# Local softmax turns and the last gate one place later, up weights in two loads, w_q high parts behind the second norm, and two of three gate-step tiles unsplit

## What was changed

In the first batch TensorE's fillers move one place back: nothing stands before the first merge, and the two softmax transposes, the values and the Gram matrix follow one place later each. ScalarE's last sigmoid gate goes from before the batch to behind the copies of its first merge, and VectorE's own mask moves with the Gram matrix. w_up is loaded as two halves, the local attention's first, with a wait for the second half before its use. ScalarE makes the first two high parts of w_q behind the second norm and the gate row, and between the halves of h2; VectorE's low parts follow. In the gate steps 22 tiles of 64 to 95 are unsplit (those not divisible by three) where 16 were (the odd ones).

```diff
@@ -47,7 +47,7 @@
 HOT_SETS = 2
 SQ_RING = 4
 G_STEPS = P // 4
-NATIVE = list(range(3, 47, 2)) + list(range(65, 97, 2))
+NATIVE = list(range(3, 47, 2)) + [n for n in range(64, 96) if n % 3]
 BIG = 1.0e30
 LOWEST = -3.0e38
 BATCHES = [(0, 1, 2), (3, 4, 5), (6, 7)]
@@ -516,9 +516,11 @@
             for p in range(10, 14):
                 late_pair(p)
             sp.wait_ge(vt_mm, TILES)
+            up_rows = a["w_up"].rearrange("(s k p) n -> p s k n", s=2, p=P)
+            sp.dma_start(w_up[:, 1], up_rows[:, 1]).then_inc(up_in, 16)
             sp.wait_ge(gram_mm, TILES)
             sp.wait_ge(kq_mm, 1)
-            sp.dma_start(w_up[:], a["w_up"].rearrange("(s k p) n -> p s k n", s=2, p=P)).then_inc(up_in, 16)
+            sp.dma_start(w_up[:, 0], up_rows[:, 0]).then_inc(masks_in, 16)
             late_pair(14)
             late_pair(15)
             sp.wait_ge(gmo_done, 1)
@@ -885,7 +887,7 @@
 
 
             between = {
-                0: [lambda: swa_turn(0), lambda: swa_turn(1), swa_values, own_gram, None],
+                0: [None, lambda: swa_turn(0), lambda: swa_turn(1), swa_values, own_gram],
                 3: [lambda: scan_kv(0), lambda: scan_wS(1), lambda: scan_kv(1), lambda: scan_wS(2), lambda: scan_kv(2)],
                 6: [lambda: scan_wS(3), lambda: scan_kv(3), lambda: scan_wS(4), lambda: scan_kv(4), lambda: scan_wS(5)],
             }
@@ -898,7 +900,8 @@
                 pe.wait_ge(invT_in, 64)
                 for w, t in enumerate(tiles):
                     each_head(2 * w, lambda h, o: mul(o, L[t][:, h], XT[t][:, h])).then_inc(lv_s, 1)
-                fill[0]()
+                if fill[0] is not None:
+                    fill[0]()
                 pe.wait_ge(inv_in, 64)
                 for w, t in enumerate(tiles):
                     pe.wait_ge(vb_done, t + 1)
@@ -919,8 +922,7 @@
                     pe.wait_ge(kb_ready, 2 * t + 1)
                     each_head(2 * w, lambda h, o: mul(o, XT[t][:, h], vb[w][:, h]))
                     each_head(2 * w + 1, lambda h, o: mul(o, kbe[w][:, h], XT[t][:, h])).then_inc(fin_mm, 1)
-                if fill[4] is not None:
-                    fill[4]()
+                fill[4]()
             scan_kv(5)
 
 
@@ -944,6 +946,7 @@
             pe.wait_ge(on_done, 1)
             each_head(1, lambda h, o: pe.transpose(o, o1[:, h], ident)).then_inc(ot_mm, 1)
             pe.wait_ge(ot_copied, 1)
+            pe.wait_ge(masks_in, 48)
             for half in range(2):
                 up(oT, 0, half, 4 + half).then_inc(ydn_mm, 1)
             for half in range(2):
@@ -1295,7 +1298,10 @@
                 act.wait_ge(row_mm, r + 1)
                 row = gate2row[:].rearrange("p (a n) -> p a n", a=2) if r else gate1row
                 act.activation(row, two(2 + 2 * r).rearrange("p (a n) -> p a n", a=2), ACT.Copy).then_inc(row_copied, 1)
-            between = {0: [lambda: swa_turned(0), lambda: swa_turned(1), swa_out, own_decay, None],
+            def last_gate():
+                act.preload_act_table_set("sigmoid_and_others")
+                branch_gate(3)
+            between = {0: [last_gate, lambda: swa_turned(0), lambda: swa_turned(1), swa_out, own_decay],
                        }
             act.preload_act_table_set("natural_log_exp_and_others")
             q_norm()
@@ -1303,8 +1309,6 @@
             branch_gate(2)
             act.preload_act_table_set("natural_log_exp_and_others")
             swa_exp()
-            act.preload_act_table_set("sigmoid_and_others")
-            branch_gate(3)
             for tiles in BATCHES:
                 fill = between.get(tiles[0], [None] * 5)
 
@@ -1368,8 +1372,9 @@
                 me.mark(act.activation(rs2, ss2[:, 1:2], ACT.Ln, scale=1.0 / D, bias=rs2))
                 me.wait()
                 act.activation(rs2, rs2, ACT.Exp, scale=-0.5).then_inc(rs2_ready, 1)
-            row_norm(x2, x2sq, 0, [lambda: query_weights_high(0), lambda: query_weights_high(1)])
+            row_norm(x2, x2sq, 0)
             row_out(1)
+            query_weights_high(0)
             act.wait_ge(cmod_ready, 1)
             for i, half in enumerate((1, 0)):
                 act.wait_ge(h2_mm, i + 1)
@@ -1380,6 +1385,8 @@
                 ks = slice(4 * half, 4 * half + 4)
                 act.wait_ge(h2_copied, 2 * i + 1)
                 act.activation(h2hi[:, ks], h2T[:, ks], ACT.Copy).then_inc(h2_copied, 1)
+                if i == 0:
+                    query_weights_high(1)
             for i in range(2, DC):
                 query_weights_high(i)
 
@@ -1719,7 +1726,7 @@
                 return x[r0:r0 + w, :, r0 + w:r0 + 2 * w]
 
             between = {
-                0: [swa_norm, lambda: late_ada(1), lambda: late_ada(1), lambda: (own_mask(), late_ada(1), own_A()), lambda: late_ada(1)],
+                0: [swa_norm, lambda: late_ada(1), lambda: late_ada(1), lambda: late_ada(1), lambda: (own_mask(), late_ada(1), own_A())],
                 3: [lambda: (scan_state(0), late_ada(1)), lambda: (scan_new(1), late_ada(1)), lambda: (scan_state(1), late_ada(1)),
                     lambda: (scan_new(2), late_ada(1)), lambda: (scan_state(2), late_ada(1), late_mod(0))],
                 6: [lambda: (scan_new(3), late_ada(1)), lambda: (scan_state(3), late_ada(1)), lambda: scan_new(4),
@@ -1798,15 +1805,14 @@
                 ks = slice(4 * half, 4 * half + 4)
                 dve.wait_ge(h2_copied, 2 * i + 2)
                 dve.tensor_tensor(h2lo[:, ks], h2T[:, ks], h2hi[:, ks].bitcast(F32), ALU.subtract).then_inc(h2_lo, 1)
-            query_weights_low(0)
             dve.wait_ge(rs2_ready, 1)
             dve.wait_ge(x2_done, 2)
             dve.tensor_scalar(rs2_diag[:], ident, rs2, None, ALU.mult).then_inc(h2_done, 1)
+            query_weights_low(0)
+            h2_low(0, 1)
             query_weights_low(1)
-            h2_low(0, 1)
-            query_weights_low(2)
             h2_low(1, 0)
-            for i in range(3, DC):
+            for i in range(2, DC):
                 query_weights_low(i)
```

## The program it belongs to

```python
def gated_delta_rule_chunked(q, k, v, log_decay, beta):      # chunks of 64 tokens, 4 heads of 128
    ...
    lower = jnp.where(strict, jnp.einsum('nbhid,nbhjd->nbhij', kb, kc) * gam, 0.0)
    t_inv = lax.linalg.triangular_solve(eye + lower, eye, left_side=True, lower=True, unit_diagonal=True)
    u = jnp.einsum('nbhij,nbhje->nbhie', t_inv, vc * bt[..., None])
    w = jnp.einsum('nbhij,nbhjd->nbhid', t_inv, kb * jnp.exp(g)[..., None])
    ...
    def step(state, inp):
        v_new = u_c - jnp.einsum('bhcd,bhde->bhce', w_c, state)
        o = jnp.einsum('bhcd,bhde->bhce', q_d, state) + jnp.einsum('bhij,bhje->bhie', a_c, v_new)
        state = state * jnp.exp(gl)[..., None, None] + jnp.einsum('bhcd,bhce->bhde', k_d, v_new)
        return state, o

def peer_ffn(x, w_q, sub_keys, u_emb, v_emb):                # 8 heads, 128 x 128 experts, top 16
    def block(xb):
        q = (xb @ w_q).astype(f32).reshape(PEER_TOKEN_BLOCK, PEER_HEADS, 2, PEER_D_HALF)
        s = jnp.einsum('thpd,hpnd->thpn', q, sub_keys.astype(f32))
        sv, si = lax.top_k(s, K)
        ...
        gate = jax.nn.softmax(cv, axis=-1)
        act = jax.nn.gelu(jnp.einsum('thkd,td->thk', u_emb[e], xb).astype(f32), approximate=False)
        return jnp.einsum('thk,thkd->td', (gate * act).astype(xb.dtype), v_emb[e])

def reference(x, c, ...):                                    # x: 1 x 1024 x 1024, one layer
    ...
        h = rms_norm(x, norm1_gain[l]) * (1.0 + scale1) + shift1
        dn_qkv, dn_a, dn_b, dn_z, sw_q, sw_k, sw_v, g_dn, g_sw = split_columns(h @ w_in[l], IN_SIZES)
        ...
        y_dn = o_dn.reshape(B_, S_, DN_V_W) @ w_dn_up[l]
        o_sw = swa_sink_attention(...)                       # window of two chunks, softmax with a sink
        y_sw = o_sw @ w_swa_up[l]
        merged = jax.nn.sigmoid(g_dn) * y_dn + jax.nn.sigmoid(g_sw) * y_sw
        x = x + gate1 * (merged @ w_out[l])
        h2 = rms_norm(x, norm2_gain[l]) * (1.0 + scale2) + shift2
        x = x + gate2 * peer_ffn(h2, peer_w_q[l], peer_sub_keys[l], peer_u[l], peer_v[l])
    return rms_norm(x, final_gain)
```

## Baseline

| | |
|---|---|
| time, median of 3 runs | 860.38 us (859.05 to 860.62) |
| the profiled execution: its time, its span | 865.75 us, 863.7 us (core 3) |
| spans of the cores | 838.2 to 863.7 us |
| busy: PE, DVE, ACT | 767.5, 684.2, 467.8 us |
| chain that ended last | PE 43%, DVE 28%, DMA 24% |

### Its profile

One profiled execution on the slowest core, in us unless ns is written; L12 is line 12 of the kernel. 1 busy time (PEld: TensorE's weight loads), 2 busy tenths in 40 slices (PEclk: granted clock), 3 DMA queues, 4 the chain that ended last, 5 costly groups with the idle time before them and its releaser, 6 DMA issues.

```text
span 863.7 us, 9824 instructions; the slowest of 8 cores (838.2 to 863.7 us)
## 1 busy us (share of the span) xinstructions
PE 767.5 (89%) x3597; PEld 568.3 (66%) x3597; DVE 684.2 (79%) x1036; ACT 467.8 (54%) x710; POOL 64.6 (7%) x42
## 2 busy tenths in 40 slices
PE   7079999999989979799999999889999999588896
PEld 2057677885489964486665775656888866466674
DVE  1898898678935645478999989999999978577796
ACT  3043434561464312673456855568888767366684
POOL 0063000403403200000000000000000000000000
PEclk9679999999999999899999999999999999799998
DMA  8960063978533489966999875545999999999971
GB/s 262 329 212 1 1 195 120 298 233 243 167 112 99 137 278 289 343 244 206 329 358 338 270 263 187 187 160 193 324 329 329 332 312 328 315 293 319 324 300 46
DMA packets 66532, 207.39 MB, mean 240 GB/s; under 512 B 15794, under 2 KB 37042, under 8 KB 48948
## 3 DMA queue, kind: packets, MB, share of 16 engines
q1 hardware_dynamic: 66484, 206.76, 73.5%
HBM read 204.64 MB, written 2.10 MB: 239 GB/s over the span
## 4 chain that ended last, share of the span: by engine, by line
PE 43%; DVE 28%; DMA 24%; ACT 2%; issue 2%; SPq 1%; DVEq 0%; ACTq 0%
DMA raw<-in_v 14%; PE ps L641 9%; PE ps L643 9%; PE ps L642 9%; PE ps L695 8%; DVE low_part L1822 4%; DVE hot L1939 4%; DMA ada<-in_adaT 4%; PE ps L1041 4%; DMA wq<-in_w_q 3%; DVE kv L1530 3%; DMA w_up<-in_w_up 2%; DVE W L1959 2%; DVE hot L1945 2%; PE ps L1056 1%
## 5 line engine op out<-in xcount | busy, mean ns | idle before, releaser
L1822 DVE TENSOR_TENSOR low_part<-raw,high_part 128x1024 fp32r<-128x1024 f32 x218 | 257.3, 1220 | 43.8 <-ACT high_part L1392 42.8
L1392 ACT ACTIVATE high_part<-raw 128x1024 fp32r<-128x1024 f32 x218 | 222.1, 1059 | 68.4 <-DMA raw<-in_v 57.7
L641 PE MATMUL ps<-high_part,wthl 128*128 128x512 f32 x256 | 104.4, 408 | 21.8 <-DVE low_part L1822 20.9
L642 PE MATMUL ps<-low_part,wthl 128*128 128x512 f32 x256 | 101.1, 395 | 0.0
L643 PE MATMUL ps<-high_part,wthl 128*128 128x512 f32 x256 | 100.6, 393 | 0.0
L641 PE MATMUL ps<-high_part,h2hi 128*128 128x512 f32 x180 | 79.5, 441 | 4.1 <-DVE low_part L1822 4.0
L641 PEld LDWEIGHTS ps<-high_part,wthl 128*128 128x128 f32 x256 | 48.5, 189 | 45.1 <-issue 23.3
L641 PE MATMUL ps<-hhi,whi 128*128 128x512 f32 x128 | 52.2, 408 | 26.4 <-DVE hlo L1500 26.4
L1041 PE MATMUL ps<-raw,h2T 128*128 128x512 f32 x152 | 71.4, 592 | 0.0
L643 PE MATMUL ps<-high_part,h2lo 128*128 128x512 f32 x180 | 70.7, 393 | 0.0
L642 PE MATMUL ps<-low_part,h2hi 128*128 128x512 f32 x180 | 70.4, 391 | 0.0
(11 more groups left out here) (322 smaller groups left out, 1363.8 us busy)
## 6 DMA issues: line engine op xcount, KB each, us to landing
raw<-in_u SPq DMA_DIRECT2D x64, 1024.0 KB, 7.7
raw<-in_v SPq DMA_DIRECT2D x64, 1024.0 KB, 26.7
XH<-in_adaT SPq DMA_DIRECT2D x32, 512.0 KB, 8.0
wg<-in_w_own SPq DMA_DIRECT2D x4, 2048.0 KB, 17.3
wq<-in_w_q SPq DMA_DIRECT2D x2, 4096.0 KB, 32.3
ada<-in_adaT SPq DMA_DIRECT2D x3, 2048.0 KB, 21.5
XH<-in_xT SPq DMA_DIRECT2D x2, 2048.0 KB, 14.7
wraw<-in_w_kv SPq DMA_DIRECT2D x4, 1024.0 KB, 16.5
```

What stands on the lines that cost most here:

```text
L641: pe.matmul(o, wh, xh, start=start, stop=False)
L642: pe.matmul(o, wh, xl, start=False, stop=False)
L1392: act.activation(high_of(n).rearrange("p a n -> p (a n)"), raw_of(n).rearrange("p a n -> p (a n)"), ACT.Copy).then_inc(part_high, 1)
L1822: dve.tensor_tensor(low_of(i), raw_of(i), high_of(i).bitcast(F32), ALU.subtract).then_inc(low_dve, 1)
```

## Forecast, written ahead of the run

Three engines were taken to limit in turn where the change acts, VectorE in the gate steps. Gains of 5 + 4 + 2.5 + 1 = 12.5 us, less 1.5 us for new waits, gave 849.4 us, range 844.5 to 856.

## Measured

The kernel now needs 1.5% less time.

The changed kernel takes 847.04 us, the median of 4 runs (846.28 to 849.31), against 860.5 us for the kernel before; the ratio is 0.9848 with a 95% interval of 0.9827 to 0.9870. That is 13.5 us less; 849.4 us had been predicted, 11 us less. In some executions the cores of a die show a lower granted clock and the time is some per cent longer; the times and ratios in this document leave those out. The profiled execution took 849.31 us, its cores' spans 829.3 to 847.3 us (before: 838.2 to 863.7).

A forecast was written before the change was run, and what follows sets the result against it.

The forecast's parts named there:

- new waits: Whole kernel: 1.5 us taken off the 12.5 us sum for waits that take the place of those removed.
- Gate steps: VectorE bounds; six subtractions at 1.0 us go, TensorE's 2 us more mostly fit its idle time: 5 us kept.
- The up weights: TensorE's 3.1 us wait for the 4 MB load goes, the needed half landing some 10 us earlier: 4 us in all.
- slow matmuls: First up matmuls, slow behind the wait for w_up: perhaps 1 us of the 4 us goes with that wait.
- The local attention: TensorE waits 2.9 us for the softmax before the first merge; the merge goes ahead after ScalarE's copy: 2.5 us.
- The norm: Second norm: scaled diagonal 3 us earlier, but one copy and w_q's third block still hold the queries: 1 us counted.
- strongest way to the other side: Load-limited stretches absorb all the gain and the six dearer tiles bind TensorE for 2 us: 862 us.

The follow-up runs named there:

- two runs meant to test the spread: The kernel before with the up weights in two loads, once with w_q's high parts behind the norm, once without; their times were 877 to 886 us.

## Review

### Why the prediction was right, and which of its terms were off

The prediction named four places, gave them 5, 4, 2.5 and 1 us, took 1.5 off for new waits and came to 11 us; 13.5 were measured, 860.5 to 847.04 us, ratio 0.9848 (0.9827 to 0.9870).

**The main cause is the sum of four shorter stretches, with the gate steps the largest.** By the mean of the eight cores the gate steps gave 4.6 us (102.6 to 98.0), the stretch from the issue of w_up to that of w_out 2.6 (28.2 to 25.6), the local attention with the first merges 2.4 (57.7 to 55.3) and the norm with the queries 0.6 (68.9 to 68.3), together 10.2 us. With the list of unsplit tiles alone put back the gate steps took 102.7 us and the kernel 852.4; with one load of the up weights 28.4 us and 851.9; with the old places of the first batch 57.6 us and 851.2; with the copies of w_q ahead of the norm 69.5 instead of 68.3 us and 850.2, where the kernel before took 861.0 on that chip. Each stretch went back when its part did, while the others stayed within 0.6 us (the local attention within 1.2), so the attribution is shown for the stretches. The four times alone would give 17.7 us together, so they do not size the parts. The two load-limited stretches between, behind the key scores and behind the gate steps, kept their lengths to 0.1 us, so nothing was absorbed on the way to the v tiles.

**Gate steps: right.** The forecast read them as bound by VectorE and counted a subtraction at 1.0 us, by the steps of 3.50 us with one and 2.48 without, and not at its 1.22 us of busy time. Six fewer, less something for TensorE's dearer tiles, were to give 5 us; it was 4.6. TensorE's busy share rose from 91% to 95% of the stretch, and the one-hot builds waited 5.5 us for TensorE in all, where it had been 4.0.

**The up weights: right in kind, too large in the mean.** Four microseconds were forecast, 3 for the wait and 1 for slow matmuls behind it, and 2.6 came in the mean core (3.0 by the medians). The forecast read one core. In the kernel before the load took 17.3 to 20.9 us and TensorE's wait for it was 1.7 to 3.1 us on four cores, 1.2 and 1.3 on two and none on two; the stretch took 29.7 to 30.1 us on the first four and 26.4 to 26.6 on the others. In the changed kernel it takes 25.2 us on six cores and 26.6 and 26.7 on two. So the four cores that waited longest gained 3.3 to 4.9 us, about what was forecast, and the others 1.4 at most. The needed half landed 13.4 us after its issue on core 3, not 10 us earlier than the 20.9 of the whole but 7.5; it was still in time.

The microsecond for slow matmuls came on five of the eight cores, and not on the one that was read. Where the stretch takes 25.2 us the granted clock stays at 1.00; the two cores with 26.6 and 26.7, core 3 among them, still have a spell at 1.2 GHz, which costs 1.5 us. Before, six of the eight cores had one there. What makes it fall is not settled by these traces: all eight cores of the changed kernel have the same two waits of 0.78 and 1.21 us for the scan's state ahead of the up matmuls, and the clock fell on two of them. The Trainium skill's page "TensorE: Matmul & The Clock Gate", "What's actually happening", says that the clock is gated by how busy the engine has been recently; the traces show both a granted 0.50 and 1.00 behind these two waits, so the waits alone do not tell which comes.

**The local attention: right.** 2.5 us were forecast, and 2.4 measured in the mean. The forecast's reading held: TensorE's wait of 2.88 us for the softmax became one of 1.10 us for ScalarE's copy. Cores without a spell at 1.2 GHz in this stretch took 56.2 or 56.3 us before and 53.7 to 54.4 after; three cores of the changed kernel had such a spell and took 56.5, 56.6 and 59.5.

**The norm: right.** The diagonal came three microseconds sooner in the forecast and one was counted; measured were 0.6 us between the kernels and 1.2 with the part put back. On core 3 TensorE's wait ahead of the diagonal fell from 4.60 to 1.49 us, and its idle time ahead of the first query matmul, which now waits for a low part of h2 behind one of w_q, rose from 1.38 to 3.31. Here too the core that was read was a slow one: the wait for the diagonal was 4.0 to 4.9 us on four cores and 2.2 to 2.9 on the others, and from the issue of w_out to the first query matmul the eight cores took 36.8 to 40.4 us before and 37.2 all after.

**What the forecast did not have** is the rest. It took 1.5 us off for waits that would take the place of others, and instead the v tiles, on which the change does nothing, took less: 211.0 to 203.4 us in the mean of the profiled executions, 217.5 to 211.8 on the slowest core of each. Part of the 7.6 us in the mean is likely chance of this execution: of the changed kernel's four it has the shortest mean span of the cores, 836.1 us against 839.2 to 841.6. With three of the four parts the v tiles took 209 to 211 us, with the list alone 214.4. In the kernel before six of eight cores had waits of 4.2 to 8.6 us for a load there, each with slow matmuls behind it; in the changed kernel none was over 1.1 us. In eleven traces such waits stand mostly where the cores reach the v tiles 14 us or more apart (before 13.9, after 7.5), and the change did narrow that. But a kernel with only the new list of unsplit tiles and the new places of the first batch was 11.5 us apart and had short v tiles (203.5 us), and two runs meant to test the spread ran at a granted clock of 0.81 for part of the time on four and six cores. The new places of the first batch sort these traces as well: with them no trace has such a wait on more than two cores, without them four of five have it on six or more. So it stays open whether the narrower spread, these places or chance gave the last three of the 13.5 us.

The forecast's strongest way to the other side, that the load-limited stretches absorb the gain, did not happen: the load-limited stretch behind the gate steps took 48.0 us before and 47.9 after.

### What to carry to other kernels

Cost an instruction on the bounding engine by the step with it less the step without it (1.0 us here), not by its busy time (1.22), and check how much idle time the other engine of the step has before work is moved to it. A wait differs from core to core (0 to 3.1 us for the up weights), and so does the clock behind it: read the stretch and its granted clock on every core before the wait of one core goes into a sum. Where an operand is needed ahead of its neighbour, load it apart and first; where a wait is taken from a chain, look for what the engine needs next: behind the norm 1.9 of the 3.1 us that one wait lost came back in the next.

### What the runs showed of the hardware

In the changed kernel's profiled execution the v tiles run at two rates, and the cores of a pair share theirs: from 660 to 780 us, while all cores still load, cores 0 to 3, 6 and 7 read 333 to 334 GB/s each, and cores 4 and 5 read 321. The same up to 820 us (length; busy; clock; DMA share; GB/s), first core 3, then core 4:

```profile
660.00:820.00 160.00, 152.56 (x629) 114.72 (x628) 136.36 (x130) 117.02 (x129) 0.00 (x0) 1.00 1.00 336
```

```profile
660.00:820.00 160.00, 146.07 (x593) 107.69 (x592) 128.34 (x122) 109.95 (x122) 0.00 (x0) 1.00 1.00 318
```

The first kind finishes the v tiles in 200 to 202 us, the second in 210 to 212, and since the metric is the slowest core, one pair at the lower rate sets the time. In the kernel before and in the four with one part put back all eight cores read 317 to 325 GB/s over the same 160 us. The Trainium skill's page "HBM Reference", "Specifications (TRN2)", says that the two cores of a domain share its bandwidth, about 358 GB/s each with both streaming; the trace agrees in the pairing, and both rates lie below that figure. Why a pair takes one or the other was not found.

A spell at the lower clock has a price that repeats. In all seven traces with the up weights in two loads, on all 56 cores, the stretch from the issue of w_up to that of w_out is 25.2 us where the granted clock stays at 1.00 and 26.6 to 26.7 where it has one spell at 0.50 (18 cores of the 56), so it costs 1.5 us there.
